# Q and K projection slabs two to four of each dense layer as seven half-size products

## The chip, the cores and the metric

The program runs on one core of one Trainium2 chip. TensorE (PE) multiplies matrices; VectorE (DVE), ScalarE (ACT) and GpSimd (POOL) do the elementwise work; SyncE (SP) issues the DMAs that bring weights in. Each engine has its own instruction stream, runs it in order, and waits on semaphores that the others raise. The metric is the time of the whole program on the device in microseconds, lower is better.

## The reference, cut to what matters

The program computes a first block (a bidirectional gated DeltaNet mixer and a mixture of 16 experts) and then a second block of two dense layers, all in float32, for 256 tokens of width 1024. The change is in the dense layers:

```python
for l in range(2):
    x = x + 0.5 * swiglu_ffn(rms_norm(x, g_ffn1[l]), w_up1[l], w_down1[l])
    h = rms_norm(x, g_mix[l])
    z = h @ w_in[l]                    # q, k, v are 1024 columns each
    q = rms_norm(q by head, g_q); k = rms_norm(k by head, g_k)   # 16 heads of 64
    o = forgetting_attention(q, k, v, f_logit)
    ...                                # RG-LRU branch, gates, output projection
    x = x + 0.5 * swiglu_ffn(rms_norm(x, g_ffn2[l]), w_up2[l], w_down2[l])
```

## The kernel before, in words

**Slabs and the ring.** A dense layer is a fixed list of weight slabs, `LAYER_PLAN`. A slab is 1024 rows by 512 columns (2 MB). SP loads slab i into slot i mod 3 of a ring of `NRD` = 3 slots, once PE has finished slab i-3 (semaphore `slab_free`). In each layer slab 17 is the first Q slab, 18 the second, 19 and 20 are the two K slabs, 21 is the small slab of the forget gate (16 columns), 22 and 23 are the V slabs, and then come the eight slabs of the mix stage.

**Two ways of computing a slab.** The plain way (L1939) takes 32 matmuls of a 128x128 weight tile by 256 tokens; a float32 matmul is two records in the profile, so 64 records. The other way, used for 10 of 11 up-projection slabs (L1868), the down slabs (L1916), the V slabs (L1961), the mix slabs (L2071) and the tail (L2164), is a seven-product scheme of Strassen's kind. The slab and the activations are each cut into 2x2 quarters, and seven products of half size are made instead of eight. It needs four sums of weight quarters S1 to S4 (DVE, each 128x1024 elements), four sums of activation quarters T1 to T4 (once for all slabs that share the input), three copies of partial results out of PSUM by ACT (P1, P5 and U2), three adds by DVE that join a product with such a copy (J11, J22, J12), and one quarter that is taken straight from PSUM when the slab is done (J21). The last of the seven products accumulates into the bank that J22 reads, so PE waits for J22 before it.

**The Q/K part.** After slab 17 (`first_slab`, which is plain and runs under the layer's norm), slabs 18 to 20 are plain. They are handled in half slabs of 256 columns b = 2 to 7, in banks b mod 4. Each half of Q or K (b = 0 to 7, four heads each) is then normed per head: ACT squares it (L2325), PE sums the squares over each head with a constant mask (`qk_sums`, L1928), ACT takes the root (L2315) into the single tile `rnb`, DVE takes the reciprocal (L2723) and multiplies (L2726). `rnb` is one buffer: root b waits for norm b-1, and norm b for root b. PE places the sums of half b-2 behind the matmuls of half b, and a bank is used again when the norm two slabs back has read it.

**The V part.** It runs from the forget gate's slab to the end of slab 23. S1 and S2 of slab 22 are made by DVE behind norm 4, S3 and S4 behind norm 5 (`v_wsums`).

Of the kernel before, what the change touches and what calls it, by code (L numbers as in the profile page):

```python
# [1620 lines left out]
def second_block(nc, env, out, ctx):  # L1621

    def sb(name, shape):
# [104 lines left out]
    V_BANKS = ((0, 1, 7), (2, 3, 7))  # L1728

    def v_up_at(s, event):  # L1730
        return 61 + 6 * s + event

    def v_joined_at(s, event):
        return 30 + 3 * s + event

    def v_copied_at(s, event):
        return 31 + 3 * s + event

    def v_wsum_at(s, event):
        return 64 + 4 * s + event  # L1740

# [27 lines left out]
    def tail_up_at(v, event):  # L1769
        return 121 + 6 * v + event  # L1770

    def tail_joined_at(v, event):
        return 68 + 4 * v - (v == 4) + event

    def tail_copied_at(v, event):
        return 61 + 3 * v + event

    def tail_wsum_at(v, event):
        return 104 + 4 * v + event

# [19 lines left out]
    def tensor(pe):  # L1800
        for l in range(LAYERS):
# [122 lines left out]
            def qk_sums(b):  # L1924
# [3 lines left out]
                nc.tensor.matmul(ps[4 + b % 2][:, :], const[:, C_BD, :], sqb[:, b % 2, :], start=True, stop=True).then_inc(ly.next("qk_sum_ps"), 1)  # L1928

            first_slab(1, "qk_ps")  # L1930
            for s in range(1, 4):
                w = take()
                for b in (2 * s, 2 * s + 1):
                    if b >= 4:
                        pe.wait_ge(ly.sem["qk_norm"], ly.value(l, "qk_norm", b - 3))
                    for j in range(2):
                        jj = 2 * (b % 2) + j
                        for k in range(KC):
                            i = nc.tensor.matmul(ps[b % 4][:, j * T:(j + 1) * T], w[:, k * 512 + jj * P:k * 512 + (jj + 1) * P], uT[:, k, :],  # L1939
                                                 start=(j == 0 and k == 0), stop=(k == KC - 1), skip_group_check=True)  # L1940
                    if b % 2 == 0:
                        i.then_inc(ly.next("qk_ps"), 1)
                    else:
                        used(i)
                    qk_sums(b - 2)

            w = take()
            for k in range(KC):
# [3 lines left out]
            for s in range(2):  # L1952
# [20 lines left out]
                if s == 0:  # L1973
                    qk_sums(6)
                pe.wait_ge(ly.sem["qk_norm"], ly.value(l, "qk_norm", 5 + 2 * s))
# [3 lines left out]
                pe.wait_ge(ly.sem["qk_norm"], ly.value(l, "qk_norm", 6 + 2 * s))  # L1979
                summed(1)  # L1980
# [3 lines left out]
                product(X, T2, S2).then_inc(ly.next("up_ps"), 1)  # L1984
                if s:
                    pe.wait_ge(ly.sem["joined"], ly.value(l, "joined", v_joined_at(0, J_11)))
                product(Z, uT[:, 4:8, 0:P], w[:, 4:8, 0:256], start=True).then_inc(ly.next("up_ps"), 1)
# [247 lines left out]
    def scalar(act):  # L2235
        act.wait_ge(env.lvecs, 1)
        for l in range(LAYERS):
# [78 lines left out]

            for b in range(8):
                if b < 2:
                    act.wait_ge(ly.sem["q_sc"], ly.value(l, "q_sc", b + 1))
                    x = qn[:, 2 * b:2 * b + 2, :].rearrange("p k t -> p (k t)")  # L2320
                else:
                    act.wait_ge(*bank_of_run(l, "qk_ps", b, S_QK))
                    act.wait_ge(ly.sem["qk_sum_ps"], ly.value(l, "qk_sum_ps", b - 1))
                    x = ps[b % 4][:, :]
                nc.scalar.activation(sqb[:, b % 2, :], x, ACT.Square).then_inc(ly.next("qk_sq"), 1)  # L2325
                if b >= 2:
                    qk_root(b - 2)

# [148 lines left out]
    def vector(dve):  # L2477
        for l in range(LAYERS):
# [30 lines left out]
            def norm(n):  # L2509
                if l or n:  # L2510
                    for half in range(2):
                        dve.wait_ge(ly.sem["nsq"], ly.value(l, "nsq", 4 * n + (2 if n == 2 else 3) * (1 - half) + 4 * half))
                        i = nc.vector.tensor_tensor(sqn[:, 4 * half:4 * half + 2, :], sqn[:, 4 * half:4 * half + 2, :], sqn[:, 4 * half + 2:4 * half + 4, :], ALU.add)
                    i.then_inc(ly.next("nred"), 1)
                    dve.wait_ge(ly.sem["nred"], ly.value(l, "nred", 2 * n + 1))
                    nc.vector.tensor_tensor(sqn[:, 0:2, :], sqn[:, 0:2, :], sqn[:, 4:6, :], ALU.add).then_inc(ly.next("nred"), 1)
                if n != 1:
                    wsums(n // 2, 1, True)
                    wsums(n // 2, 1, False)
                dve.wait_ge(ly.sem["nroot"], ly.value(l, "nroot", n + 1))  # L2520
                link(nc.vector.reciprocal(rnb[:, 0:T], rnb[:, 0:T]))
                for k in range(KC):
                    nc.vector.tensor_tensor(uT[:, k, :], ug[:, k, :], rnb[:, 0:T], ALU.mult).then_inc(ly.next("xn"), 1)
                if n != 1:
                    xsums(n // 2)
                else:
                    dve.wait_ge(ly.sem["xn"], ly.value(l, "xn", 16))
                    sums_of_x(xsum, [uT[:, 4 * i:4 * i + 4, t * P:(t + 1) * P] for i in range(2) for t in range(2)], v_xsum_at)

            def summed(ins):  # L2530
# [51 lines left out]
            def ffn(n):  # L2582
                for b in range(2):
                    dve.wait_ge(*bank_of_run(l, "up_ps", b, S_UP[n], 151 * n))
                    nc.vector.tensor_tensor(hid[:, 2 * b:2 * b + 2, :], two(ps[b][:, :]), rn2, ALU.mult).then_inc(ly.next("gate_sc"), 1)
# [45 lines left out]

                dve.wait_ge(ly.sem["up_copy"], ly.value(l, "up_copy", 76 * n + 31))
                half_added(0, 0, p1)
# [60 lines left out]
            def v_wsums(s, first):  # L2694
# [5 lines left out]
                if first:  # L2700
                    dve.wait_ge(env.full[layer_slot(i)], full_at(l, i))
                    nc.vector.tensor_tensor(S1, A21, A22, ALU.add).then_inc(ly.next("wsums"), 1)
# [17 lines left out]

            for b in range(8):
# [3 lines left out]
                raw = qn[:, 2 * b:2 * b + 2, :] if b < 2 else two(ps[b % 4][:, :])  # L2725
                nc.vector.scalar_tensor_tensor(dst[:, 2 * (b % 4):2 * (b % 4) + 2, :], raw, vl[:, g:g + 1], two(rnb[:]), ALU.mult, ALU.mult).then_inc(ly.next("qk_norm"), 1)  # L2726
# [382 lines left out]
```

## Time and profile before

| | |
|---|---|
| median of 3 runs | 2835.54 us (2835.29 to 2837.15) |
| span of the profiled execution | 2830.4 us, 5.1 us under the median |
| PE busy | 2409.2 us, 85% of the span |
| DVE busy | 1191.7 us, 42% |
| ACT busy | 511.7 us, 18% |
| layer 0, Q/K slabs 18 to 20 | 1598.6 to 1645.3 us |
| layer 0, V part | 1645.3 to 1676.7 us |
| layer 1, end of the Q/K slabs and of the V part | 2369.9 us, 2401.4 us |

The first 1330 us or so belong to the first block, where the expert weights' DMAs set the pace; from about 1340 us to the end the dense layers run, and there PE is busy nearly all the time. The page of the profile gives busy time, a chain of waits and the costliest groups; the questions here are about two stretches of 78 us, so the rows below come mostly from the views by time.

### The profile page before, as it was taken

What the parts mean: (1) busy time and instruction counts of PE and PEld (TensorE: products, weight loads), DVE (VectorE), ACT (ScalarE), POOL (GpSimd) and SP (SyncE); (2) the same over time, 40 slices, a digit from 0 to 9 for tenths busy, and PEclk for the clock granted to TensorE, in tenths of its full rate; (3) what the DMA queues carried; (4) which work ended last, traced back from release to release, by engine and by line L of the source; (5) the groups of instructions that cost most, each with busy time, mean ns of one, the idle gap of its engine ahead of it and who ended that gap; (6) DMA issues with size and microseconds to landing.
All of it is one profiled execution on the core that took longest, in us unless ns stands there. A gap on an engine that the chain in (4) does not pass through costs nothing.

```text
span 2830.4 us, 44524 instructions
## 1 busy us (share of the span) xinstructions
PE 2409.2 (85%) x19567; PEld 1858.3 (66%) x19567; DVE 1191.7 (42%) x2186; ACT 511.7 (18%) x1133; POOL 151.5 (5%) x274
## 2 busy tenths in 40 slices
PE   7989988556666665665899999999999999999999
PEld 4666774112211221111799989999999997999999
DVE  2555532000000000000565577774665657776555
ACT  4444421000000000000210125411011011451200
POOL 0364420000000000000000000000000000000000
PEclk9999989887876877778999999999999999999999
DMA  7544439999999999999554344344444443334443
GB/s 256 157 106 127 135 108 414 425 427 427 428 427 428 428 427 428 428 428 428 217 179 164 120 157 151 125 166 163 168 175 159 176 157 135 138 131 153 176 148 121
DMA packets 209230, 687.11 MB, mean 243 GB/s; under 512 B 36588, under 2 KB 73869, under 8 KB 183437
## 3 DMA queue, kind: packets, MB, share of 16 engines
q1 hardware_dynamic: 204685, 683.74, 62.6%
q8 instruction: 155, 2.54, 0.4%
q10 hardware_dynamic: 4352, 0.53, 0.1%
q14 instruction: 38, 0.31, 0.0%
HBM read 680.04 MB, written 4.19 MB: 242 GB/s over the span
## 4 chain that ended last, share of the span: by engine, by line
PE 65%; DMA 28%; DVE 3%; SPq 2%; ACT 1%; issue 1%; ACTq 0%; DVEq 0%
PE bank L1868 18%; PE bank L1916 10%; DMA slab_ring<-in_moe_w_up 7%; PE bank L2071 7%; DMA slab_ring_more<-in_moe_w_down 7%; DMA slab_ring_more<-in_moe_w_up 6%; DMA slab_ring<-in_moe_w_down 5%; PE bank L381 5%; PE bank L2164 4%; PE bank L1939 3%; PE bank L1374 3%; PE bank L1835 3%; SPq L1281 2%; DMA slab_ring_more<-in_moe_w_gate 1%; PE bank L1961 1%; PE bank L410 1%
## 5 line engine op out<-in xcount | busy, mean ns | idle before, releaser
L1374 PE MATMUL bank<-slab_ring,chosen_xT 128*32 128x512 f32 x1248 | 207.4, 802 | 125.1 <-DMA slab_ring<-in_moe_w_gate 62.6
L1868 PE MATMUL bank<-slab_ring 128*128 128x128 f32 x2560 | 299.0, 275 | 0.4 <-ACT lru_gelu L2278 0.4
L1868 PEld LDWEIGHTS bank<-slab_ring 128*128 128x128 f32 x2560 | 292.3, 192 | 0.5 <-issue 0.5
L1531 DVE TENSOR_TENSOR beaten_then_hidden<-bank,beaten_then_hidden 128x512 f32<-128x512 f32 x16 | 11.1, 691 | 564.8 <-PE bank L1374 564.8
L1868 PE MATMUL bank<-layer_uT,slab_ring 128*128 128x128 f32 x1920 | 227.5, 275 | 0.0
L1374 PEld LDWEIGHTS bank<-slab_ring,chosen_xT 128*32 128x32 f32 x1248 | 39.6, 130 | 281.0 <-DMA slab_ring<-in_moe_w_up 109.8
L1868 PEld LDWEIGHTS bank<-layer_uT,slab_ring 128*128 128x128 f32 x1920 | 221.1, 192 | 0.2
L1374 PE MATMUL bank<-slab_ring_more,chosen_xT 128*32 128x512 f32 x800 | 134.0, 805 | 93.7 <-DMA slab_ring_more<-in_moe_w_up 48.9
L1916 PE MATMUL bank<-slab_ring 128*128 128x128 f32 x1408 | 165.7, 275 | 0.0
L1916 PEld LDWEIGHTS bank<-slab_ring 128*128 128x128 f32 x1408 | 161.4, 192 | 0.0
L1374 PEld LDWEIGHTS bank<-slab_ring_more,chosen_xT 128*32 128x32 f32 x800 | 25.2, 129 | 195.6 <-DMA slab_ring_more<-in_moe_w_up 79.7
L1452 ACT ACTIVATE beaten_then_hidden<-bank 128x512 f32<-128x512 f32 x16 | 9.6, 597 | 755.4 <-PE bank L1374 755.4
L1374 PE MATMUL bank<-slab_ring,beaten_then_hidden 128*32 128x256 f32 x1216 | 99.4, 489 | 53.3 <-DMA slab_ring<-in_moe_w_down 47.1
L381 PE MATMUL bank<-uT,slab_ring 128*128 128x512 f32 (+1 forms) x384 | 141.8, 526 | 0.0
L1916 PE MATMUL bank<-ffn_hidden,slab_ring 128*128 128x128 f32 x1056 | 126.4, 275 | 0.0
L2071 PE MATMUL bank<-slab_ring 128*128 128x128 f32 x1024 | 126.0, 276 | 0.0
L1916 PEld LDWEIGHTS bank<-ffn_hidden,slab_ring 128*128 128x128 f32 x1056 | 122.1, 192 | 0.0
L2071 PEld LDWEIGHTS bank<-slab_ring 128*128 128x128 f32 x1024 | 119.2, 192 | 2.4 <-issue 2.4
L1536 DVE COPY beaten_then_hidden<-bank 128x256 f32<-128x256 f32 x16 | 6.8, 424 | 260.9 <-PE bank L1374 260.9
L2574 DVE TENSOR_TENSOR slab_ring<-slab_ring 128x1024 f32<-128x1024 f32 (+1 forms) x64 | 76.0, 1187 | 93.5 <-PE bank L1916 70.5
L1374 PEld LDWEIGHTS bank<-slab_ring,beaten_then_hidden 128*32 128x32 f32 x1216 | 44.4, 136 | 105.3 <-DMA slab_ring<-in_moe_w_down 60.1
L381 PEld LDWEIGHTS bank<-uT,slab_ring 128*128 128x128 f32 x384 | 72.4, 192 | 58.1 <-issue 54.6
(458 smaller groups left out, 3691.1 us busy)
## 6 DMA issues: line engine op xcount, KB each, us to landing
slab_ring<-in_w_up SPq DMA_DIRECT2D x44, 2048.0 KB, 7.9
slab_ring<-in_moe_w_up SPq DMA_DIRECT2D x39, 2048.0 KB, 45.5
slab_ring<-in_moe_w_gate SPq DMA_DIRECT2D x39, 2048.0 KB, 45.2
slab_ring<-in_moe_w_down SPq DMA_DIRECT2D x38, 2048.0 KB, 45.9
slab_ring<-in_w_in SPq DMA_DIRECT2D x28, 2048.0 KB, 8.0
slab_ring_more<-in_moe_w_down SPq DMA_DIRECT2D x26, 2048.0 KB, 46.7
slab_ring_more<-in_moe_w_gate SPq DMA_DIRECT2D x25, 2048.0 KB, 45.2
slab_ring_more<-in_moe_w_up SPq DMA_DIRECT2D x25, 2048.0 KB, 46.0
```

Source lines behind the costliest of these rows:

```text
L381: i = nc.tensor.matmul(out, wh[:, k, j, :], uT[:, k, tok0:2 * T], start=(start and k == 0), stop=(k == KC - 1), skip_group_check=True)
L410: i = nc.tensor.matmul(ps[2][:, T + t * P:T + (t + 1) * P], uT[:, k, T + t * P:T + (t + 1) * P], wh[:, k, 3, :], start=False, stop=(k == K ...
L1281: sp.dma_start(to, src).then_inc(s_rows, 16)
L1374: ins = nc.tensor.matmul(out[32 * c:32 * c + 32, 0:cols], x, slot_of((q * EXPERT_SLABS + i) % NRE).rearrange("p (k n) -> p k n", k=2 if co ...
L1835: i = nc.tensor.matmul(ps[j // 2][:, (j % 2) * T:(j % 2 + 1) * T], w[:, k * 512 + j * P:k * 512 + (j + 1) * P], ug[:, k, :], start=(j % 2 ...
L1868: i = nc.tensor.matmul(out[:, j * P:(j + 1) * P], a[:, k, j * P:(j + 1) * P], x[:, k, :], start=(start and j == 0 and k == 0), stop=(k == ...
L1916: i = nc.tensor.matmul(ps[BANK[m]][:, j * P:(j + 1) * P], a[:, k, j * P:(j + 1) * P], x[:, k, :], start=(d == 0 and j == 0 and k == 0), st ...
L1939: i = nc.tensor.matmul(ps[b % 4][:, j * T:(j + 1) * T], w[:, k * 512 + jj * P:k * 512 + (jj + 1) * P], uT[:, k, :], start=(j == 0 and k == ...
L1961: i = nc.tensor.matmul(out, x[:, k, :], a[:, k, :], start=(start and k == 0), stop=(k == 3), skip_group_check=True)
L2071: i = nc.tensor.matmul(out[:, j * P:(j + 1) * P], a[:, k, j * P:(j + 1) * P], b[:, k, :], start=(start and j == 0 and k == 0), stop=(k == ...
L2164: i = nc.tensor.matmul(out[:, j * P:(j + 1) * P], a[:, k, j * P:(j + 1) * P], b[:, k, :], start=(start and j == 0 and k == 0), stop=(k == ...
L2574: nc.vector.tensor_tensor(S1, A21, A22, ALU.add).then_inc(ly.next("wsums"), 1)
```

## The change

The three plain slabs 18 to 20 of each layer are computed by a new function `qk_slab(q)`, q = 0 to 2, with seven products of half size, as the V slabs are. The sums T1 to T4 of the activations exist already, made for V. New on DVE are `qk_wsums` (four sums per slab), `qk_joined` (three joins and a copy per slab); new on ACT is `qk_copied` (three copies per slab). The norms (`qk_normed`) and the squares (`qk_squares`) now read q and k from SBUF, where the joins put them, and the norm's roots are taken in another place. The number of sums of squares, roots and norms is the same. The banks change, and with them PE's waits.

```diff
-            for s in range(1, 4):
-                w = take()
-                for b in (2 * s, 2 * s + 1):
...
-                    qk_sums(b - 2)
+            def qk_slab(q):
...
+                product(X, w[:, 0:4, 0:256], uT[:, 0:4, 0:P], start=True).then_inc(ly.next("up_ps"), 1)
+                summed(1)
+                product(Y, S1, T1, start=True).then_inc(ly.next("up_ps"), 1)
+                qk_sums(2 * q)
+                summed(2)
+                copied(K_P1)
+                product(X, S2, T2).then_inc(ly.next("up_ps"), 1)
+                product(Z, w[:, 4:8, 0:256], uT[:, 4:8, 0:P], start=True).then_inc(ly.next("up_ps"), 1)
+                qk_sums(2 * q + 1)
+                summed(3)
+                copied(K_U2)
+                product(X, S3, T3).then_inc(ly.next("up_ps"), 1)
+                summed(4)
+                copied(K_P5)
+                product(Y, S4, uT[:, 4:8, P:]).then_inc(ly.next("up_ps"), 1)
+                pe.wait_ge(ly.sem["joined"], ly.value(l, "joined", qk_joined_at(q, J_22)))
+                used(product(X, w[:, 4:8, 256:512], T4))
...
+            for q in range(3):
+                qk_copied(q, 0)
+                qk_copied(q, 2)
+                qk_root(2 * q)
+                qk_copied(q, 1)
+                qk_root(2 * q + 1)
+                qk_squares(2 * q + 2)
+                qk_squares(2 * q + 3)
...
                 if n != 1:
                     wsums(n // 2, 1, True)
                     wsums(n // 2, 1, False)
+                else:
+                    qk_wsums(0, True)
+                    qk_wsums(0, False)
...
+            def qk_normed(b):
+
                 dve.wait_ge(ly.sem["qk_root"], ly.value(l, "qk_root", b + 1))
                 link(nc.vector.reciprocal(rnb[:], rnb[:]))
...
-                if b in (4, 5):
-                    v_wsums(0, b == 4)
-                elif b == 6:
-                    gates_in()
-                    v_joined(0, 0, 0, W_P2, K_P1, 2, 0)
...
+            for q in range(3):
+                if q < 2:
+                    qk_wsums(q + 1, True)
+                else:
+                    v_wsums(0, True)
+                qk_normed(2 * q)
+                qk_normed(2 * q + 1)
+                qk_joined(q, 0, 0, W_P2, K_P1, 2, 0)
+                if q < 2:
+                    qk_wsums(q + 1, False)
+                else:
+                    v_wsums(0, False)
+                qk_joined(q, 1, 1, W_P7, K_P5, 0, 2)
+                qk_joined(q, 0, 1, W_P3, K_U2, 1, 1)
+                qk_joined(q, 1, 0, None, None, 0, None)
+            gates_in()
+            qk_normed(6)
+            qk_normed(7)
+            v_joined(0, 0, 0, W_P2, K_P1, 2, 0)
```

`qk_wsums(q, ...)` and `v_wsums(0, ...)` wait until the slab that they sum has landed (`env.full`).

On PE, in layer 0 from the end of slab 17, this stands before (bank2 and so on are PSUM banks, `lru_r` holds the squares):

```order
L1939 MATMUL bank2<-layer_uT,slab_ring 128x256 x16
L1928 MATMUL bank4<-lru_r,const_masks 128x512
L1939 MATMUL bank3<-layer_uT,slab_ring 128x256 x16
L1928 MATMUL bank5<-lru_r,const_masks 128x512
L1939 MATMUL bank0<-layer_uT,slab_ring 128x256 x16
```

and this now:

```order
L1962 MATMUL bank2<-layer_uT,slab_ring 128x128 x8
L1962 MATMUL bank3<-slab_ring 128x128 x8
L1949 MATMUL bank4<-lru_r,const_masks 128x512
L1962 MATMUL bank2<-slab_ring 128x128 x8
L1962 MATMUL bank7<-layer_uT,slab_ring 128x128 x8
L1949 MATMUL bank5<-lru_r,const_masks 128x512
L1962 MATMUL bank2<-slab_ring 128x128 x8
L1962 MATMUL bank3<-layer_uT,slab_ring 128x128 x8
L1962 MATMUL bank2<-slab_ring 128x128 x8
L1962 MATMUL bank0<-layer_uT,slab_ring 128x128 x8
```

The sums of squares of a slab stood behind each half slab; they now stand behind the second and the fourth of seven products, and the ninth row is the last product, which waits for J22.

On DVE, this stood before around norms 4 and 5 (`slab_ring<-slab_ring` rows are sums of weight quarters of V slab 22):

```order
L2723 RECIPROCAL rnorms<-rnorms 128x512
L2726 SCALAR_TENSOR_TENSOR knT<-bank0,layer_vecs_all,rnorms 128x512
L2702 TENSOR_TENSOR slab_ring<-slab_ring 128x1024
L2704 TENSOR_TENSOR slab_ring<-slab_ring 128x1024
L2723 RECIPROCAL rnorms<-rnorms 128x512
L2726 SCALAR_TENSOR_TENSOR knT<-bank1,layer_vecs_all,rnorms 128x512
L2706 TENSOR_TENSOR slab_ring<-slab_ring 128x1024
L2708 TENSOR_TENSOR slab_ring<-slab_ring 128x1024
```

and this stands there now, for q = 2 (L2828 are the joins, L2824 the copy of the last quarter):

```order
L2792 TENSOR_TENSOR slab_ring<-slab_ring 128x1024
L2794 TENSOR_TENSOR slab_ring<-slab_ring 128x1024
L2814 RECIPROCAL rnorms<-rnorms 128x512
L2817 SCALAR_TENSOR_TENSOR knT<-knT,layer_vecs_all,rnorms 128x512
L2814 RECIPROCAL rnorms<-rnorms 128x512
L2817 SCALAR_TENSOR_TENSOR knT<-knT,layer_vecs_all,rnorms 128x512
L2828 TENSOR_TENSOR knT<-bank7,slab_ring 128x2x128
L2796 TENSOR_TENSOR slab_ring<-slab_ring 128x1024
L2798 TENSOR_TENSOR slab_ring<-slab_ring 128x1024
L2828 TENSOR_TENSOR knT<-bank2,slab_ring 128x2x128
L2828 TENSOR_TENSOR knT<-bank3,slab_ring 128x2x128
L2824 COPY knT<-bank2 128x2x128
```

The first two sums of slab 22 moved from behind norm 4 to ahead of it, and two norms, the first join and two sums now stand ahead of J22, the first row that writes from bank2.

## Rows read from the trace of the kernel before

**Rows 1.** The page, part 4: the chain that ended last, shares by engine.

```profile
PE 65%; DMA 28%; DVE 3%; SPq 2%; ACT 1%; issue 1%; ACTq 0%; DVEq 0%
```

**Rows 2.** Stretches, layer 0: Q/K slabs, V part. Start:end, length, busy (instructions), clock, DMA.

```profile
1598.60:1645.27 46.67, 46.67 (x205) 38.56 (x204) 23.44 (x14) 7.14 (x12) 0.00 (x0) 1.00 0.27 92
1645.27:1676.73 31.46, 30.15 (x133) 23.18 (x132) 28.09 (x28) 8.70 (x16) 0.00 (x0) 1.00 0.56 201
```

**Rows 3.** PE in order of time, layer 0: start, length, instruction, count, [idle before, releaser].

```profile
1598.59 7.07 PE L1939 MATMUL bank<-layer_uT,slab_ring 128*128 128x256 f32 x32
1605.49 1.02 PE L1928 MATMUL bank<-lru_r,const_masks 128*128 128x512 f32 x2
...
1645.27 3.63 PE L1949 MATMUL bank<-layer_uT,slab_ring 128*16 128x256 f32 x16
...
1662.72 1.99 PE L1961 MATMUL bank<-slab_ring 128*128 128x256 f32 x8 [0.45 <-DVE v_tokens L2714]
```

**Rows 4.** PE in order of time: half-size products of an up-projection slab.

```profile
1909.23 5.52 PE L1868 MATMUL bank<-slab_ring 128*128 128x128 f32 x48
1914.59 1.95 PE L1868 MATMUL bank<-layer_uT,slab_ring 128*128 128x128 f32 x16
```

**Rows 5.** DVE in order of time, layer 0.

```profile
1590.66 1.75 DVE L2521 RECIPROCAL rnorms<-rnorms 128x256 f32<-128x256 f32 x1 [2.51 <-ACT rnorms L2266]
1592.45 2.77 DVE L2523 TENSOR_TENSOR layer_uT<-lru_gelu,rnorms 128x256 f32<-128x256 f32 x8
...
1607.82 3.35 DVE L2723 RECIPROCAL rnorms<-rnorms 128x512 f32<-128x512 f32 x1 [8.34 <-ACT rnorms L2315]
...
1653.25 3.35 DVE L2723 RECIPROCAL rnorms<-rnorms 128x512 f32<-128x512 f32 x1
...
1658.19 3.35 DVE L2723 RECIPROCAL rnorms<-rnorms 128x512 f32<-128x512 f32 x1
...
1662.25 0.74 DVE L2714 TENSOR_TENSOR v_tokens<-bank,slab_ring 128x256 f32<-128x256 f32 x2
1662.91 1.21 DVE L2702 TENSOR_TENSOR slab_ring<-slab_ring 128x1024 f32<-128x1024 f32 x1
...
1665.30 1.22 DVE L2706 TENSOR_TENSOR slab_ring<-slab_ring 128x1024 f32<-128x1024 f32 x1
...
1667.57 0.41 DVE L2737 SCALAR_TENSOR_TENSOR forget<-forget 16x256 f32<-16x256 f32 x1
```

**Rows 6.** ACT in order of time, layer 0.

```profile
1606.61 0.60 ACT L2325 ACTIVATE lru_r<-bank 128x512 f32<-128x512 f32 x1 [6.47 <-PE bank L1928]
1607.11 0.68 ACT L2315 ACTIVATE rnorms<-bank,eps_col 128x512 f32<-128x512 f32 x1
```

**Rows 7.** DMA issues at 1584.10 and 1598.78 us: KB each, us from issue to landing.

```profile
slab_ring<-in_w_in SPq DMA_DIRECT2D x1, 2048.0 KB, 7.7
slab_ring<-in_w_in SPq DMA_DIRECT2D x1, 2048.0 KB, 9.0
```

**Rows 8.** PE in order of time: a matmul group at two clocks, and an idle stretch of 3.67 us.

```profile
258.13 2.05 PE L599 MATMUL bank<-slab_ring 128*128 128x128 f32 x8 [0.84 <-ACT slab_ring L806]
259.98 1.83 PE L608 MATMUL bank<-slab_ring,k_tokens 128*128 128x128 f32 x8
...
262.53 1.20 PE L599 MATMUL bank<-slab_ring 128*128 128x128 f32 x8
263.57 1.11 PE L608 MATMUL bank<-slab_ring,k_tokens 128*128 128x128 f32 x8
...
434.88 2.79 PE L1332 MATMUL bank<-const_masks,affinity 128*128 128x128 f32 x12 [3.67 <-DVE affinity L1481]
```

**Rows 9.** Stretches of these: the granted clock is the figure before the DMA share.

```profile
258.13:259.98 1.85, 1.84 (x9) 1.85 (x9) 0.00 (x0) 0.92 (x3) 1.54 (x5) 0.50 0.73 264
262.53:263.57 1.04, 1.04 (x11) 1.04 (x9) 0.66 (x3) 0.57 (x3) 0.94 (x2) 1.00 0.00 0
434.90:439.00 4.10, 4.10 (x20) 2.95 (x20) 2.79 (x16) 1.53 (x3) 0.00 (x0) 0.50 1.01 432
```

More of the change, by code:

```diff
@@ L1928, in qk_sums, with product, summed, copied @@
                 nc.tensor.matmul(ps[4 + b % 2][:, :], const[:, C_BD, :], sqb[:, b % 2, :], start=True, stop=True).then_inc(ly.next("qk_sum_ps"), 1)
-            first_slab(1, "qk_ps")
-            for s in range(1, 4):
-                w = take()
-                for b in (2 * s, 2 * s + 1):
[L1934 to L1944, printed above, removed]
-                    qk_sums(b - 2)
+            def qk_slab(q):
+                w = take().rearrange("p (k n) -> p k n", k=KC)
+                S1, S2, S3, S4 = wsum[QK_PAR[q]]
+                T1, T2, T3, T4 = xsum
+                X, Y, Z = (ps[b][:, 0:T] for b in QK_BANKS[q])
+                def product(out, a, b, start=False):
+                    for j in range(2):
+                        for k in range(4):
+                            i = nc.tensor.matmul(out[:, j * P:(j + 1) * P], a[:, k, j * P:(j + 1) * P], b[:, k, :],
+                                                 start=(start and j == 0 and k == 0), stop=(k == 3), skip_group_check=True)
+                    return i
+                def summed(event):
+                    pe.wait_ge(ly.sem["wsums"], ly.value(l, "wsums", qk_wsum_at(q, event)))
+                    if q == 0:
+                        pe.wait_ge(ly.sem["xsums"], ly.value(l, "xsums", v_xsum_at(event)))
+                def copied(event):
+                    pe.wait_ge(ly.sem["up_copy"], ly.value(l, "up_copy", qk_copied_at(q, event)))
+                if q == 1:
+                    pe.wait_ge(ly.sem["q_sc"], ly.value(l, "q_sc", 2))
+                elif q == 2:
+                    pe.wait_ge(ly.sem["joined"], ly.value(l, "joined", qk_joined_at(0, J_21)))
+                product(X, w[:, 0:4, 0:256], uT[:, 0:4, 0:P], start=True).then_inc(ly.next("up_ps"), 1)
[15 more added lines that the diff above has]
+                used(product(X, w[:, 4:8, 256:512], T4))
@@ L1947, in tensor @@
+            first_slab(1, "qk_ps")
+            for q in range(3):
+                qk_slab(q)
+            pe.wait_ge(ly.sem["joined"], ly.value(l, "joined", qk_joined_at(1, J_11)))
             w = take()
@@ L2528, in norm, with qk_wsums @@
                     sums_of_x(xsum, [uT[:, 4 * i:4 * i + 4, t * P:(t + 1) * P] for i in range(2) for t in range(2)], v_xsum_at)
+            def qk_wsums(q, first):
+                i = S_QK + 1 + q
+                w = ring[:, layer_slot(i), :].rearrange("p (k n) -> p k n", k=KC)
+                A11, A21, A12, A22 = (w[:, 4 * h:4 * h + 4, f * 256:(f + 1) * 256] for h in range(2) for f in range(2))
+                S1, S2, S3, S4 = wsum[QK_PAR[q]]
+                if first:
+                    dve.wait_ge(env.full[layer_slot(i)], full_at(l, i))
+                    dve.wait_ge(env.slab_free, through(l, S_QK + q - 1 if q else S_QK - 2))
+                    nc.vector.tensor_tensor(S1, A21, A22, ALU.add).then_inc(ly.next("wsums"), 1)
+                    dve.wait_ge(ly.sem["wsums"], ly.value(l, "wsums", qk_wsum_at(q, 1)))
+                    nc.vector.tensor_tensor(S2, S1, A11, ALU.subtract).then_inc(ly.next("wsums"), 1)
+                else:
+                    nc.vector.tensor_tensor(S3, A11, A21, ALU.subtract).then_inc(ly.next("wsums"), 1)
+                    dve.wait_ge(ly.sem["wsums"], ly.value(l, "wsums", qk_wsum_at(q, 2)))
+                    nc.vector.tensor_tensor(S4, A12, S2, ALU.subtract).then_inc(ly.next("wsums"), 1)
             def summed(ins):
@@ L2701, in v_wsums @@
                     dve.wait_ge(env.full[layer_slot(i)], full_at(l, i))
+                    dve.wait_ge(env.slab_free, through(l, S_QK + 2 + s))
                     nc.vector.tensor_tensor(S1, A21, A22, ALU.add).then_inc(ly.next("wsums"), 1)
@@ L2724, in vector, with qk_joined @@
                 dst, g = (qn, V_GQ) if b < 4 else (kn, V_GK)
-                raw = qn[:, 2 * b:2 * b + 2, :] if b < 2 else two(ps[b % 4][:, :])
-                nc.vector.scalar_tensor_tensor(dst[:, 2 * (b % 4):2 * (b % 4) + 2, :], raw, vl[:, g:g + 1], two(rnb[:]), ALU.mult, ALU.mult).then_inc(ly.next("qk_norm"), 1)
-                if b in (4, 5):
-                    v_wsums(0, b == 4)
-                elif b == 6:
-                    gates_in()
-                    v_joined(0, 0, 0, W_P2, K_P1, 2, 0)
+                x = dst[:, 2 * (b % 4):2 * (b % 4) + 2, :]
+                nc.vector.scalar_tensor_tensor(x, x, vl[:, g:g + 1], two(rnb[:]), ALU.mult, ALU.mult).then_inc(ly.next("qk_norm"), 1)
+            def qk_joined(q, i, t, made, copied, bank, own):
+                src = two(ps[QK_BANKS[q][bank]][:, 0:T])
+                if own is None:
+                    dve.wait_ge(env.slab_free, through(l, S_QK + 1 + q))
+                    ins = nc.vector.tensor_copy(qk_quarter(q, i, t), src)
+                else:
+                    dve.wait_ge(ly.sem["up_ps"], ly.value(l, "up_ps", qk_up_at(q, made)))
+                    dve.wait_ge(ly.sem["up_copy"], ly.value(l, "up_copy", qk_copied_at(q, copied)))
+                    ins = nc.vector.tensor_tensor(qk_quarter(q, i, t), src, tail_kept[QK_PAR[q]][own], ALU.add)
+                ins.then_inc(ly.next("joined"), 1)
+            for q in range(3):
+                if q < 2:
+                    qk_wsums(q + 1, True)
+                else:
+                    v_wsums(0, True)
[4 more added lines that the diff above has]
+                    qk_wsums(q + 1, False)
+                else:
+                    v_wsums(0, False)
[6 more added lines that the diff above has]
+            v_joined(0, 0, 0, W_P2, K_P1, 2, 0)
             v_joined(0, 1, 1, W_P7, K_P5, 0, 2)
```

76 lines of the change are left out of this document (45 added, 31 removed).

## The prediction

> **What bounds the kernel now.** I read the page's chain first: PE has 65% and DMA 28% of it, DVE 3%, ACT 1% [rows 1]. The DMA share lies in the first block, which the change doesn't touch. In the dense layers PE is the bound, so I went to the two stretches that the change rewrites. Over the three Q/K slabs of layer 0 PE is busy for all 46.67 us at the full clock (2.4 GHz) and DVE for 23.44; in the V part behind them PE is idle for 31.46 - 30.15 = 1.31 us, at waits on ACT and DVE such as the 0.45 us ahead of the last V product [rows 2, 3]. Layer 1 has the same pattern in the table above (V part 31.5 us), so everything is worked out for layer 0 and doubled. The reader is to see that PE has no wait at all in the Q/K slabs, that DVE is half idle there, and that DVE's idle time is spent waiting for roots: 8.34 us ahead of the first reciprocal [rows 5]. So the question isn't whether DVE has room for the new adds, but where in its queue they and the joins stand.
>
> **PE's own work.** A slab now takes (1645.27 - 1598.59)/3 = 15.56 us: two halves of 6.90 and two sums of squares of (15.56 - 13.80)/2 = 0.88 [rows 3]. A product of the new form takes (1914.59 - 1909.23)/3 = 1.787 us [rows 4]. Seven and two sums of squares make 14.27. That is 1.29 us less a slab, 7.7 us for the six. It is all that the change can give, beside the 1.3 us of waits per layer in the V part.
>
> **DVE's work per slab.** Two weight sums take 1665.30 - 1662.91 = 2.39, two more 1667.57 - 1665.30 = 2.27, a join 0.33 (half of 1662.91 - 1662.25), a norm 1662.25 - 1658.19 = 4.06 [rows 5]. With four sums, four joins or copies and two norms that is 4.66 + 1.32 + 8.12 = 14.1 us, as much as PE's 14.3. Balanced in sum; but the two engines wait for each other inside a slab, and the chain through both decides.
>
> **The chain of one slab**, from the start of its first product (0). PE makes two products and begins the sum of squares of the slab's first half at 2 x 1.787 = 3.57. From there to DVE's reciprocal it took 1607.82 - 1605.49 = 2.33, of which ACT spent 0.50 on a square that now isn't in the way [rows 3, 5, 6]: 1.83, so the first norm starts at 5.40. The next norm starts 1658.19 - 1653.25 = 4.94 later, at 10.34: with one `rnb`, its root waits for the norm before [rows 5]. The first join follows 4.06 later, at 14.40. Then DVE has one join (0.33) and two weight sums (2.27) ahead of J22, which starts at 17.00. PE's last product starts 0.47 behind J22's start (1662.72 against 1662.25 [rows 3, 5]), at 17.47, and the next slab at 17.47 + 1.79 = 19.26. PE has finished its six products and two sums at 6 x 1.787 + 2 x 0.88 = 12.48, so it idles 5.0 us ahead of the seventh. Each slab costs 19.26 - 15.56 = 3.70 us more than now instead of 1.29 less. ACT's three copies per slab are short beside its waits (a root is 0.68 [rows 6]) and fall into PE's next product or sum; I cost them at nothing. Without that cover it would be some 0.5 us a slab.
>
> **The third slab is worse.** DVE's first entry for q = 2 is the pair of sums of V slab 22, and they wait for its landing. Slab 22 goes into the slot of slab 19, which is q = 1. Its last product ends 0.16 into q = 2 (1.95 long [rows 4], 1.787 apart), and a slab of this size takes 7.7 to 9.0 us from issue to landing [rows 7]: it is there at 8.5 (7.9 to 9.2). The sums take 2.39, and only then, at 10.9 instead of 5.40, can DVE begin norm 4, whose root has been waiting. That is 5.5 more (4.9 to 6.2): the third slab takes 24.8, and PE idles 10.5 us in it. The earlier slabs are safe: slabs 19 and 20 are issued when 16 and 17 end, 14 us or more ahead of their sums.
>
> **Edits that I cost at nothing.** Before the norm's reciprocal DVE now makes four sums (4.66) where it was idle for 2.51 [rows 5]. So `uT` is complete 2.15 later than 1592.45 + 2.77 = 1595.22, at 1597.4, still 1.2 us ahead of the end of slab 17 (1598.59 [rows 3]); beyond that each microsecond would count. T1 comes one add of 0.65 later, long before the second product. In the V part the roots come earlier against PE's stream: the second of its two norms starts 3.6 (the gate's slab [rows 3]) + 1.83 + 4.94 = 10.4 behind the part's start, J22 at 10.4 + 4.06 + 0.33 = 14.8, and PE needs it at 3.6 + 2 x 0.88 + 6 x 1.79 = 16.1 (a V product taken as long as the one of [rows 4]). So the 1.31 us of waits go; I take -1.3 (0 to -1.5, as the second V slab may wait a little).
>
> **Sum at the full clock**, per layer: 2 x 19.26 + 24.8 = 63.3 against 46.7, +16.6; less 1.3 is +15.3; both layers +30.6.
>
> **The clock.** PE has run these stretches without a pause. Now it pauses for 5.0, 5.0 and 10.5 us in each layer. The trace shows what follows a pause: after 3.67 us of idle the granted clock stood at half (1.2 GHz) for the next 4.1 us of dense work [rows 8, 9]. The same eight matmuls took 1.85 us at half and 1.04 at full [rows 8, 9]. So such a stretch loses 4.1 x (1 - 1.04/1.85) = 1.8 us. It falls on the last product of the slab and the first two of the next, which are in the chain. I take 1.8 for the first pause. For the second only the slab's last product counts, since after it the load of slab 22 decides: 1.787 x 0.78 = 1.4. For the third, the longest, 2.2. That is 5.4 per layer, 10.8 in all; the ends are 0 (the clock holds) and about 20 (each pause costs two such stretches where they count).
>
> The Trainium skill says, in "TensorE: Matmul & The Clock Gate", section "Why this matters for your kernels", that idle gaps of PE beyond about 3 us between bursts bring the clock down to half; by that all six pauses do so, which the 3.67 us row bears out. The same page, under "Loop structure matters more than you think", counts DVE's copies out of PSUM as harmless to PE's warmth; by that one would expect the full clock and the sum of 30.6 alone. No row here has such a pause in a dense layer.
>
> **Forecast.** The profiled execution would have a span of 2830.4 + 30.6 + 10.8 = 2871.8. The median of the runs is 5.1 above the span of before: 2877 us.
>
> **Rivals.**
> 1. *The pauses come, the clock holds.* For it: the work between the pauses is far denser than in the first block, where the row of 3.67 us is from. Against it: nothing in the rows ties the drop to what came earlier than the pause. 2835.5 + 30.6 = 2866. 18%.
> 2. *The load of slab 22 doesn't hold DVE,* because it lands sooner or because the root of norm 4 is late by itself. Then the third slab is like the others: 2 x 5.5 less, with the clock loss 2866, without it 2855. Against it: the shortest of the landings in the rows, 7.7, is still 2.5 us later than the root. 10%.
> 3. *Two stretches at half clock after the long pauses, or PE slower than its rows in the new order.* Up to 2888. 6%.
> 4. *PE's shorter stream decides: faster.* If J22's wait were covered, that is if the time from PE's second product to J22 were under the 12.5 us of PE's own work instead of 17.5, then the change would give 7.7 us from the slabs and 2 x 1.3 from the V part: 2825. For it: the other seven-product stages of this kernel run PE almost without waits, and DVE's 14.1 us fit into 14.3. Against it: those stages have no per-head norm between the join and PE, and two norms in one buffer already take 4.94 + 4.06 of the 12.5. 4%.
>
> The forecast itself has 62%. Its own range is 2870 to 2884. The range that should hold the time 8 times in 10 reaches to the first rival: 2861 to 2886. What can be told from no change here is 0.2%, 5.7 us. Only the fourth rival lies below that; 1 or 2 in 100 for a result within it, by errors in several terms that cancel: faster 0.04, same 0.02, slower 0.94.
>
> **What would show it.** In the profile after: PE's waits have a new entry, the product line waiting for the join line of DVE, six times, four of about 5 us and two of about 10.5. The Q/K part lasts 63 to 69 us instead of 46.7, its first two slabs 19.3 to 21 us each. DVE is never idle for long except ahead of the first sum of slab 22 in q = 2, where the releaser is the DMA of `in_w_in`, for some 5 us or more. The granted clock over the Q/K part is below 1.00, about 0.8 to 0.9; if it reads 1.00, rival 1 was right. The V part has at most a few tenths of waits. The forecast is wrong if PE shows no wait for a join, or if the pauses are there and the time isn't.

## The result and the profile after

| | before | changed |
|---|---|---|
| median | 2836.35 us (4 runs) | 2877.24 us (4 runs, 2875.82 to 2879.09) |
| ratio | | 1.0148, interval 1.0137 to 1.0160 |
| span of the profiled execution | 2830.4 us | 2877.2 us |

The change makes the program 40.9 us slower by the medians; 2877 us was forecast. (In the experiments below, "the ratio" is to the kernel before, run in turn on the same chip; kernels of different turns are compared by their ratios, a thousandth being 2.8 us. That kernel's own runs lie between 2827.5 and 2839 us, but for one of 8925 us that is left out, so tenths of a microsecond are read from the traces alone.)

The page's chain and busy line: DVE has 5% of the chain instead of 3%, PE 60% instead of 65% [rows 1], though PE is busy for 3.7 us more than before (2412.9 us against 2409.2).

```profile
PE 2412.9 (84%) x19855; PEld 1876.2 (65%) x19855; DVE 1229.6 (43%) x2234; ACT 520.6 (18%) x1151; POOL 151.8 (5%) x274
...
PE 60%; DMA 29%; DVE 5%; SPq 1%; ACT 1%; POOL 1%; issue 1%; ACTq 0%; DVEq 0%
```

The stretches that answer to [rows 2]: Q/K slabs and V part of layer 0, then of layer 1. Columns: start:end, length, then busy time (instructions) of PE, weight loads, DVE, ACT and POOL, granted clock, DMA share and GB/s.

```profile
1602.21:1671.43 69.22, 48.74 (x349) 45.07 (x347) 44.91 (x40) 11.85 (x22) 0.00 (x0) 0.85 0.18 62
1671.43:1701.55 30.12, 29.92 (x134) 23.36 (x133) 22.11 (x24) 8.38 (x15) 0.00 (x0) 1.00 0.58 210
2348.64:2417.11 68.47, 49.35 (x349) 45.68 (x347) 44.92 (x40) 11.85 (x22) 0.00 (x0) 0.86 0.18 63
2417.11:2448.13 31.02, 30.83 (x133) 23.58 (x133) 22.11 (x24) 8.38 (x15) 0.00 (x0) 0.97 0.57 203
```

The Q/K slabs take 69.22 and 68.47 us instead of 46.68, the V part 30.12 and 31.02 instead of about 31.4. Together that is 22.5 - 1.3 + 21.8 - 0.4 = 42.6 us. PE is busy for 48.74 us of the 69.22, DVE for 44.91 instead of 23.44, and the granted clock is 0.85 where it was 1.00. The spans differ by 46.8; 3.6 of it lie ahead of layer 0's Q/K slabs (their start is at 1602.21 instead of 1598.59), in the first block, where nothing was changed.

What PE waited for in the dense layers: line, releaser, us in total, times, longest.

```profile
PE bank L1962 <- DVE knT L2828: 29.9, 4, 10.8
PE bank L1962 <- DVE qnT L2828: 9.7, 2, 4.8
```

Six waits, 39.6 us, none of which was there before. PE in order of time in layer 0, each slab's first product, the first sum of squares, and the sixth and seventh product (answering to [rows 3]):

```profile
1602.21 1.95 PE L1962 MATMUL bank<-layer_uT,slab_ring 128*128 128x128 f32 x16
...
1605.79 1.02 PE L1949 MATMUL bank<-lru_r,const_masks 128*128 128x512 f32 x2
...
1612.86 1.95 PE L1962 MATMUL bank<-layer_uT,slab_ring 128*128 128x128 f32 x16
1619.65 3.78 PE L1962 MATMUL bank<-slab_ring 128*128 128x128 f32 x16 [4.84 <-DVE qnT L2828]
1623.23 2.18 PE L1962 MATMUL bank<-layer_uT,slab_ring 128*128 128x128 f32 x16
...
1634.10 1.95 PE L1962 MATMUL bank<-layer_uT,slab_ring 128*128 128x128 f32 x16
1640.89 3.60 PE L1962 MATMUL bank<-slab_ring 128*128 128x128 f32 x16 [4.84 <-DVE knT L2828]
1644.33 1.95 PE L1962 MATMUL bank<-layer_uT,slab_ring 128*128 128x128 f32 x16
...
1654.98 1.95 PE L1962 MATMUL bank<-layer_uT,slab_ring 128*128 128x128 f32 x16
1667.72 3.78 PE L1962 MATMUL bank<-slab_ring 128*128 128x128 f32 x16 [10.79 <-DVE knT L2828]
1671.43 3.63 PE L2005 MATMUL bank<-layer_uT,slab_ring 128*16 128x256 f32 x16
```

The slabs take 1623.23 - 1602.21 = 21.02, 21.10 and 27.10 us. The product ahead of which PE waited 4.84 us took 3.58 us to the next start (1619.65 to 1623.23), twice the 1.79 of the others.

DVE in the first slab of layer 0 and at the start of the third (answering to [rows 5]):

```profile
1598.15 2.77 DVE L2595 TENSOR_TENSOR layer_uT<-lru_gelu,rnorms 128x256 f32<-128x256 f32 x8
...
1607.57 3.35 DVE L2814 RECIPROCAL rnorms<-rnorms 128x512 f32<-128x512 f32 x1 [0.40 <-ACT rnorms L2369]
...
1612.52 3.35 DVE L2814 RECIPROCAL rnorms<-rnorms 128x512 f32<-128x512 f32 x1 [0.81 <-ACT rnorms L2369]
...
1616.58 0.42 DVE L2828 TENSOR_TENSOR qnT<-bank,slab_ring 128x256 f32<-128x256 f32 x1
1616.91 1.22 DVE L2615 TENSOR_TENSOR slab_ring<-slab_ring 128x1024 f32<-128x1024 f32 x1
1618.05 1.22 DVE L2617 TENSOR_TENSOR slab_ring<-slab_ring 128x1024 f32<-128x1024 f32 x1
1619.18 0.75 DVE L2828 TENSOR_TENSOR qnT<-bank,slab_ring 128x256 f32<-128x256 f32 x2
...
1653.24 1.23 DVE L2792 TENSOR_TENSOR slab_ring<-slab_ring 128x1024 f32<-128x1024 f32 x1 [8.29 <-DMA slab_ring<-in_w_in]
1654.50 1.22 DVE L2794 TENSOR_TENSOR slab_ring<-slab_ring 128x1024 f32<-128x1024 f32 x1
1655.65 3.34 DVE L2814 RECIPROCAL rnorms<-rnorms 128x512 f32<-128x512 f32 x1
```

From the first reciprocal (1607.57) to the second 4.95, to J11 4.06 more, then the two sums, J22 at 1619.18: 11.61 us from the first reciprocal to J22, 11.60 forecast (17.00 - 5.40). In the third slab DVE stands for 8.29 us until slab 22 has landed, at 1653.24, which is 8.91 behind the slab's start (8.5 forecast). In layer 1 the slab landed 7.6 us behind its issue, 7.87 behind the slab's start, and the third pause there is 9.44 us. In layer 0 its issue answers to [rows 7]: KB, us to landing.

```profile
slab_ring<-in_w_in SPq DMA_DIRECT2D x1, 2048.0 KB, 8.7
```

### The profile page after: what moved, and what is told of

Read it like the earlier page. It is cut to its first block, busy times and chain, and to the rows that moved or that the text cites. A ratio compares the mean times of both kernels' runs of the same rounds, so it can differ in the third digit from the quotient of the medians.

```text
span 2877.2 us, 45216 instructions
## 1 busy us (share of the span) xinstructions
PE 2412.9 (84%) x19855; PEld 1876.2 (65%) x19855; DVE 1229.6 (43%) x2234; ACT 520.6 (18%) x1151; POOL 151.8 (5%) x274
## 3 DMA queue, kind: packets, MB, share of 16 engines
q8 instruction: 157, 2.57, 0.4%
## 4 chain that ended last, share of the span: by engine, by line
PE 60%; DMA 29%; DVE 5%; SPq 1%; ACT 1%; POOL 1%; issue 1%; ACTq 0%; DVEq 0%
PE bank L1889 17%; PE bank L1937 9%; DMA slab_ring<-in_moe_w_down 7%; PE bank L2125 7%; DMA slab_ring_more<-in_moe_w_down 7%; DMA slab_ring<-in_moe_w_up 6%; DMA slab_ring_more<-in_moe_w_up 6%; PE bank L381 4%; PE bank L2218 4%; PE bank L1374 3%; PE bank L1856 2%; DVE rnorms L2814 1%; PE bank L1962 1%; PE bank L2101 1%; PE bank L410 1%
## 5 line engine op out<-in xcount | busy, mean ns | idle before, releaser
L1374 PE MATMUL bank<-slab_ring,chosen_xT 128*32 128x512 f32 x1248 | 198.9, 773 | 125.4 <-DMA slab_ring<-in_moe_w_up 66.2
```

Source lines behind the costliest of these rows:

```text
L1374: ins = nc.tensor.matmul(out[32 * c:32 * c + 32, 0:cols], x, slot_of((q * EXPERT_SLABS + i) % NRE).rearrange("p (k n) -> p k n", k=2 if co ...
```

## The experiments

The first three kernels change one thing in the changed kernel each. The fourth changes two orders together, and the last two change one thing in that fourth order, which came out best.

**The two sums behind the joins.**

```diff
                 qk_joined(q, 0, 0, W_P2, K_P1, 2, 0)
-                if q < 2:
-                    qk_wsums(q + 1, False)
-                else:
-                    v_wsums(0, False)
                 qk_joined(q, 1, 1, W_P7, K_P5, 0, 2)
                 qk_joined(q, 0, 1, W_P3, K_U2, 1, 1)
+                if q < 2:
+                    qk_wsums(q + 1, False)
+                else:
+                    v_wsums(0, False)
                 qk_joined(q, 1, 0, None, None, 0, None)
```

Expected: 

> DVE's two weight sums S3 and S4 of the next slab stand behind the joins J22 and J12 instead of between J11 and J22; nothing else moves. If PE's wait for J22 is the chain of norms, join and sums (the theory), J22 comes 2.27 us earlier in each of the six slabs: 2877.2 - 13.6 = 2863.6, with pauses of about 2.6, 2.6 and 8.3 us instead of 4.8, 4.8 and 10.8. If the shorter pauses let the clock hold in the first two slabs, up to 7 us less again. Rival: DVE's total work per slab (14.1 us) sets the slab, and its order doesn't matter: no change, 2877.

Measured: 2861.19 us, ratio 1.0096 (1.0081 to 1.0112). PE's three waits in layer 0:

```profile
1614.13 3.78 PE L1962 MATMUL bank<-slab_ring 128*128 128x128 f32 x16 [2.57 <-DVE qnT L2828]
...
1634.14 3.60 PE L1962 MATMUL bank<-slab_ring 128*128 128x128 f32 x16 [2.57 <-DVE knT L2828]
...
1658.84 3.78 PE L1962 MATMUL bank<-slab_ring 128*128 128x128 f32 x16 [8.65 <-DVE knT L2828]
```

The pauses are 2.57, 2.57 and 8.65 us, shorter by 2.27 in the first two and by 2.14 in the third. Over both layers PE waits 26.5 us for joins instead of 39.6, which is 13.1 less (13.6 expected): the chain stands. By the ratios the time is some 15 us less. DVE did the same work in both (44.91 us busy), so the rival, that its total sets the slab, falls. The hope that the clock would hold came true in one layer of two. The stretches behind the first pause in layer 0 and in layer 1, and PE behind the two short pauses of layer 1:

```profile
1614.13:1617.90 3.77, 3.77 (x17) 3.77 (x18) 2.54 (x3) 0.63 (x1) 0.00 (x0) 0.50 0.00 0
2355.99:2359.76 3.77, 3.77 (x33) 3.77 (x34) 3.77 (x5) 1.26 (x2) 0.00 (x0) 1.00 0.19 22
```

```profile
2355.99 2.05 PE L1962 MATMUL bank<-slab_ring 128*128 128x128 f32 x16 [2.57 <-DVE qnT L2828]
...
2373.05 2.05 PE L1962 MATMUL bank<-slab_ring 128*128 128x128 f32 x16 [2.57 <-DVE knT L2828]
```

The same pause of 2.57 us brought half the clock twice in layer 0 and not at all in layer 1. So the Q/K part is shorter than in the changed kernel by 5.6 us in layer 0 (63.58) and by 10.5 in layer 1 (57.94). What decides between the two no run shows.

**The sums of V slab 22 behind the norms.**

```diff
             for q in range(3):
                 if q < 2:
                     qk_wsums(q + 1, True)
-                else:
-                    v_wsums(0, True)
                 qk_normed(2 * q)
                 qk_normed(2 * q + 1)
                 qk_joined(q, 0, 0, W_P2, K_P1, 2, 0)
                 if q < 2:
                     qk_wsums(q + 1, False)
                 else:
+                    v_wsums(0, True)
                     v_wsums(0, False)
```

Expected: 

> In the third slab of each layer DVE's sums S1 and S2 of V slab 22 stand between J11 and S3, behind norms 4 and 5, instead of ahead of norm 4. Theory: the landing of slab 22 holds DVE for 5.5 us or more there. Then norm 4 starts when its root is ready; J22 gets the 2.4 us of sums back ahead of it. Net about -3.3 to -3.5 us a layer: 2870.5, DVE's 8.3 us of idle at the DMA gone, third pause about 7.4 us instead of 10.8. Rival: norm 4 is late by its own root, and the load hides behind it: then the two sums are only in a worse place, +2.4 us a layer, 2882.

Measured: 2872.05 us, ratio 1.0136 (1.0114 to 1.0158), some 3 us under the changed kernel by the ratios and 5 by the medians; the intervals of the ratios overlap (1.0137 to 1.0160 there), so it is the trace that decides. DVE's norm 4 and PE's third wait:

```profile
1645.35 0.42 DVE L2824 COPY knT<-bank 128x256 f32<-128x256 f32 x1 [3.36 <-PE bank L1962]
1650.50 3.35 DVE L2814 RECIPROCAL rnorms<-rnorms 128x512 f32<-128x512 f32 x1 [4.73 <-ACT rnorms L2369]
```

```profile
1664.98 3.78 PE L1962 MATMUL bank<-slab_ring 128*128 128x128 f32 x16 [7.24 <-DVE knT L2828]
1668.69 3.70 PE L2005 MATMUL bank<-layer_uT,slab_ring 128*16 128x256 f32 x16
```

The wait for the DMA is gone, norm 4 waits for its root alone (4.73 us), the third pause is 7.24 instead of 10.79, and the Q/K part ends at 1668.69 - 1603.03 = 65.66 us instead of 69.22. In layer 1 the third pause is 7.24 too, instead of 9.44. The Q/K and V parts of both layers are 6.2 us shorter together (6.6 to 7 expected). The landing was what held DVE.

**The pause filled with matmuls.**

```diff
+                spare_bank = ps[(6, 7, 6)[q]][:, 0:P]
+                for n in range(42 if q == 2 else 20):
+                    nc.tensor.matmul(spare_bank, const[:, C_ONES, :], uT[:, n % KC, 0:P], start=True, stop=True, skip_group_check=True)
                 pe.wait_ge(ly.sem["joined"], ly.value(l, "joined", qk_joined_at(q, J_22)))
                 used(product(X, w[:, 4:8, 256:512], T4))
```

Expected: 

> PE fills most of each pause ahead of the seventh product with matmuls of a constant tile into a bank that nobody reads (20 in the first two slabs, 42 in the third, some 4.5 and 9.4 us); the output is the same and no wait is moved. Theory: half clock behind each pause costs 1.8 to 2.3 us a pause, 11 us in all: 2866, granted clock 1.00 over the Q/K part, slabs of 19.3, 19.3 and about 24.9 us. Rival: the clock's loss falls beside the chain (DVE decides): 2877 though the clock reads 1.00.

Measured: 2866.68 us, ratio 1.0117 (1.0100 to 1.0133): some 9 us under the changed kernel by the ratios and 10.6 by the medians, with more work on PE. The Q/K part, the filler (L1997) with the product behind it, and DVE's first sum of slab 22:

```profile
1603.29:1666.35 63.06, 61.86 (x513) 58.31 (x511) 44.91 (x40) 11.84 (x22) 0.00 (x0) 1.00 0.20 69
```

```profile
1635.05 4.63 PE L1997 MATMUL bank<-layer_uT,const_masks 128*128 128x128 f32 x40
1640.05 2.05 PE L1962 MATMUL bank<-slab_ring 128*128 128x128 f32 x16 [0.37 <-DVE knT L2831]
1641.94 1.95 PE L1962 MATMUL bank<-layer_uT,slab_ring 128*128 128x128 f32 x16
```

```profile
1649.89 1.22 DVE L2795 TENSOR_TENSOR slab_ring<-slab_ring 128x1024 f32<-128x1024 f32 x1 [7.33 <-DMA slab_ring<-in_w_in]
```

The clock is 1.00, the product behind the wait takes 1.89 us to the next start instead of 3.4 to 3.6, and the part is 63.06 us long. The sum of the forecast at the full clock was 63.3. In the first two slabs the chain is the same as in the changed kernel (from the sixth product's start to the seventh's it is 6.79 us in both), so their 21.02 - 19.32 = 1.7 and 21.10 - 19.33 = 1.8 us are the clock's. In the third slab slab 22 was there 1649.89 - 1641.94 = 7.95 us behind the slab's start, 0.96 sooner than in the changed kernel. So of its 27.10 - 24.41 = 2.7 us 1.0 is the later landing and 1.7 the clock. Of the 69.22 - 63.06 = 6.2 us in this layer, 5.2 are the clock's. In layer 1, where the landings agree within 0.1 us, the whole 68.47 - 63.04 = 5.4 us are, and another 0.9 in the V part.

**The join before the second norm.**

```diff
             for q in range(3):
                 if q < 2:
                     qk_wsums(q + 1, True)
-                else:
-                    v_wsums(0, True)
                 qk_normed(2 * q)
-                qk_normed(2 * q + 1)
                 qk_joined(q, 0, 0, W_P2, K_P1, 2, 0)
                 if q < 2:
                     qk_wsums(q + 1, False)
                 else:
-                    v_wsums(0, False)
+                    v_wsums(0, True)
                 qk_joined(q, 1, 1, W_P7, K_P5, 0, 2)
+                qk_normed(2 * q + 1)
                 qk_joined(q, 0, 1, W_P3, K_U2, 1, 1)
+                if q == 2:
+                    v_wsums(0, False)
                 qk_joined(q, 1, 0, None, None, 0, None)
```

Expected: 

> DVE's order in a slab: first norm, J11, two weight sums, J22, second norm, J12, (S3 and S4 of V in the third slab), copy; V slab 22's sums stand behind norm 4. Theory: both things that made the time longer were orders in DVE's queue, so PE's own 14.3 us now set each slab: Q/K part 43.3 instead of 46.7 us, V part about 31; 4.4 us a layer less than the plain slabs, 2836.4 - 8.8 = 2827.6, pauses below 0.3 us, clock 1.00. Rival: DVE's 14.1 us of work per slab against PE's 14.3 leave no room, so a wait of 1 to 2 us a slab stays and the time is 2835 to 2845.

Measured: 2825.95 us (10 runs), ratio 0.9972 (0.9963 to 0.9981). It beats both kernels: by the ratios it is some 50 us under the changed one, and it is 0.28% (7.7 us) under the one before. Q/K slabs and V part of layer 0, and DVE through the second norm of its first slab:

```profile
1602.68:1646.02 43.34, 43.33 (x350) 40.00 (x348) 39.88 (x36) 10.55 (x21) 0.00 (x0) 1.00 0.29 100
```

```profile
1608.03 3.35 DVE L2814 RECIPROCAL rnorms<-rnorms 128x512 f32<-128x512 f32 x1 [0.40 <-ACT rnorms L2369]
...
1612.08 0.42 DVE L2828 TENSOR_TENSOR qnT<-bank,slab_ring 128x256 f32<-128x256 f32 x1
1612.42 1.22 DVE L2615 TENSOR_TENSOR slab_ring<-slab_ring 128x1024 f32<-128x1024 f32 x1
...
1614.69 0.42 DVE L2828 TENSOR_TENSOR qnT<-bank,slab_ring 128x256 f32<-128x256 f32 x1
1615.02 3.34 DVE L2814 RECIPROCAL rnorms<-rnorms 128x512 f32<-128x512 f32 x1
...
1619.07 0.42 DVE L2828 TENSOR_TENSOR qnT<-bank,slab_ring 128x256 f32<-128x256 f32 x1
1619.40 0.42 DVE L2824 COPY qnT<-bank 128x256 f32<-128x256 f32 x1
```

43.34 us, 43.3 expected, and none of PE's waits over 0.1 us in it; the V part behind it is 30.10 us. Layer 1 has the same two lengths. DVE's 14.1 us of work per slab and PE's 14.3 do fit; J22 now stands at 1614.69, 6.66 us behind the first reciprocal instead of 11.61. The rival, that the two leave no room, falls. The edit moves two things at once, the second norm and the sums of V; the next kernel tells them apart.

**The sums of slab 22 ahead of norm 4, in the good order.**

```diff
                 if q < 2:
                     qk_wsums(q + 1, True)
+                else:
+                    v_wsums(0, True)
                 qk_normed(2 * q)
                 qk_joined(q, 0, 0, W_P2, K_P1, 2, 0)
                 if q < 2:
                     qk_wsums(q + 1, False)
-                else:
-                    v_wsums(0, True)
                 qk_joined(q, 1, 1, W_P7, K_P5, 0, 2)
```

Expected: 

> The order of e4, but the sums S1 and S2 of V slab 22 stand ahead of norm 4 again, as in the changed kernel: one entry of DVE's queue moved, in a kernel that otherwise has no pause. Theory: slab 22 lands some 8.7 us behind the start of the third slab, norm 4 starts at 11.1 instead of 5.4, PE pauses about 3.7 us ahead of its seventh product, and the clock costs 1.5 us or so behind it: +4 to +5 us a layer, 2826 + 9 = 2835. Rival: with the shorter order the room in DVE's queue hides the landing: 2826 to 2828.

Measured: 2834.84 us (10 runs), ratio 1.000 (0.999 to 1.001). One entry of a queue, the pair of sums, gives the whole gain back, some 8 us by the ratios (9 expected). DVE's wait for the landing, PE's pause and the two groups behind it:

```profile
1638.14 1.23 DVE L2792 TENSOR_TENSOR slab_ring<-slab_ring 128x1024 f32<-128x1024 f32 x1 [5.42 <-DMA slab_ring<-in_w_in]
```

```profile
1645.39 2.77 PE L1962 MATMUL bank<-slab_ring 128*128 128x128 f32 x16 [2.85 <-DVE knT L2828]
1648.09 4.52 PE L2005 MATMUL bank<-layer_uT,slab_ring 128*16 128x256 f32 x16
```

The pause is 2.85 us (3.7 was expected; 0.5 of the difference is that DVE was released 8.2 us behind the slab's start, not 8.7). The product and the gate's slab behind it are 2.77 and 4.52 us long instead of 1.95 and 3.63: some 1.7 us for the clock beside 2.85 of pause. In layer 1 the pause is 2.44 us, and the product behind it takes 3.53 us to the next start, at a granted clock of 0.53.

**Two adds more under slab 17.**

```diff
                     qk_wsums(0, True)
                     qk_wsums(0, False)
+                    for half in range(2):
+                        nc.vector.tensor_tensor(kn[:, 4 * half:4 * half + 4, :], hT[:, 0:4, :], hT[:, 4:8, :], ALU.add)
```

Expected: 

> The order of e4, with two more adds of 128x1024 ahead of the norm's reciprocal under slab 17 (2.3 us; their result is not used). The forecast costed the four sums placed there at nothing, with 1.2 us of cover before PE needs uT. Theory: 2.3 us is 1.0 us more than the cover, and DVE's whole chain of the first slab is late by it, which has little room to catch up (14.1 of 14.3 us): +1.0 to +2.3 us a layer, 2828 to 2831. Rival: there is more cover than computed, no change from e4.

Measured: 2830.63 us (10 runs), ratio 0.9985 (0.9975 to 0.9994) against 0.9972 without them: 1.3 thousandths, some 3.7 us, 1.8 a layer. The two intervals overlap a little (0.9963 to 0.9981 there), so here too the trace decides. It has the wait for `uT`:

```profile
1603.16 2.05 PE L1962 MATMUL bank<-layer_uT,slab_ring 128*128 128x128 f32 x16 [0.87 <-DVE layer_uT L2597]
```

0.87 us of PE's wait are left of 2.3 us of adds, so 1.4 were covered (1.2 computed). The Q/K part is 1647.24 - 1603.16 = 44.08 us long behind that, 0.74 more than without the adds: what is late at the start of DVE's chain isn't all caught up. Layer 1 shows the same (0.86 and 44.08 us), which makes 3.2 us in all, and the rival of more cover falls. In the changed kernel the four sums under slab 17 cost nothing, as forecast, but with little to spare: `uT` is complete at 1598.15 + 2.77 = 1600.92, 1.3 us ahead of PE's first product.

## Why the prediction was right

- *PE's own work, 14.27 us a slab.* Shown where nothing else decides: 43.34/3 = 14.4 us in the kernel with the join before the second norm, with no pause in it.
- *The chain of one slab, 19.26 us at the full clock.* With the clock held by filler the first slabs took 1622.61 - 1603.29 = 19.32 and 1641.94 - 1622.61 = 19.33. The pause was forecast at 5.0, measured 4.84.
- *The landing of slab 22, +5.5 us in the third slab.* The third pause was forecast at 10.5, measured 10.79 in layer 0 and 9.44 in layer 1, with landings 8.91 and 7.87 us behind the slab's start where 8.5 was forecast; moving the two sums out of its way took the wait at the DMA away.
- *The sum at the full clock, 63.3 us a layer.* 63.06 with the pauses filled.
- *The clock, 5.4 us a layer* (1.8, 1.4, 2.2). Against the kernel with the pauses filled, the slabs of layer 0 lost 1.7, 1.8 and 1.7 us to the clock, 5.2 in all, and layer 1 lost 5.4 and 0.9 more in the gate's slab. The sum was right, its parts less so. The second was under-sized: I had rightly counted one product at half clock, but by a ratio of 1.78 from a group that took 1.04 us at full clock [rows 8, 9], and that product took 3.44 us to the next start against 1.79 at full, with 0.2 us more carried over from the first pause. In layer 0 the half clock fell almost wholly on the product behind the pause, and hardly on the two after it, which I had counted too. The third was over-sized in layer 0, where a landing 0.4 us later than forecast made up for it.
- *The V part, -1.3 us.* 30.12 against 31.46 in layer 0. In layer 1 it was -0.4 only: there the half clock lasts into the gate's slab, by 0.9 us. This I had counted in the third pause's 2.2.
- *The edits at nothing.* The four sums under slab 17 left 1.3 us of cover; PE has no wait for ACT's copies in the Q/K part.

The term that came out by luck is the last one of the sum. I added 5.1 us from span to median as measured on the kernel before. In every run on record the span is 1.7 to 2.1 us under that run's own time, so some 3 us of the 5.1 were scatter. The changed kernel's profiled execution had 1.9 between the two, and its first block ran 3.6 us longer, which no step of mine contained. The two nearly cancel in the total. The first block's code is the same in all eight kernels, and layer 0's Q/K slabs start anywhere from 1598.6 to 1603.3 us in them, so the 3.6 us lie within its scatter. What the steps themselves forecast is 30.6 + 10.8 = 41.4 us, and the two stretches of both layers gave 42.6.

The rival of a held clock is refuted for these pauses by the granted clock of 0.85; behind pauses of 2.57 us it held two times in four. The rival in which the load is hidden is refuted twice, by DVE's waits for the landing of 8.29 us in the changed kernel and 5.42 us in the good order. The rival of the faster side was right in its condition: once J22 is ready in PE's own 12.5 us, the change is worth nearly what it promised. The trace gives 6.7 us from the slabs (7.7 promised) and 2.6 from the V parts (2.6 promised), and the runs 7.7 us in all.

## What to carry to other kernels

A scheme that trades matmuls for adds must be judged by the chain inside a step: count what stands on the adding engine's in-order queue between the result that a wait needs and the wait, not the engine's busy share. Keep out of that stretch what has its own wait, above all the first reader of a buffer whose DMA was issued only one step ago; here one such entry was worth some 8 us. Having the second norm behind J22 instead of ahead of it (with S3 and S4 behind J12 in the third slab) was worth some 42, by the ratios of the changed kernel and of the one with the sums ahead again. Where the multiplying engine must pause for long, add to the pause the half clock behind it; here it came behind every pause of 4.84 us or more.

## What the runs showed of the hardware

Behind each of the 14 pauses of 4.84 to 10.79 us in the midst of dense matmuls the next product ran at about half clock (granted 0.50 to 0.57 until the next group's start). Between 2.44 and 2.85 us it went both ways: of four pauses of 2.57 us two brought half clock (0.50 over the 3.77 us behind the first) and two left it at 1.00, and those of 2.44 and 2.85 us brought 0.53 and 0.71 over the product behind them. So the length of the pause alone doesn't decide there, and no run shows what does. The waits of 0.87 us behind slab 17 left the next product at 1.00. In the kernel before, from 1376 us to the end, no wait of PE was over 0.9 us and the clock read 1.00.

The loss didn't grow with the pause. Counted from start to start in layer 0 it was 1.9 and 1.6 us behind the pauses of 4.84, 1.7 behind 10.79, and 3.0 behind the first 2.57, where two products ran slow (3.58 and 3.05 us instead of 1.89 and 1.79). Matmuls whose result nobody reads kept the clock at 1.00 and made the program some 9 us faster, though PE was busy for 61.86 us of the Q/K part instead of 48.74. The Trainium skill, in "TensorE: Matmul & The Clock Gate", section "Why this matters for your kernels", gives gaps of over about 3 us as what to avoid. The pauses over 4.8 us agree with that, and four of the six between 2.44 and 2.85 us brought a lower clock all the same.
